# Output projection of a decoder layer as three fp32r products with split operands, and a new order of the loads around it

**Trace summary.** How to read it: one execution, slowest core, us unless ns; L and a number is a source line. 1 busy time by engine, 2 the same in 40 slices (tenths; PEclk the granted TensorE clock), 3 DMA queues, 4 the chain that set the end, 5 groups by cost and what they waited for, 6 DMA issues and landing times.

```text
span 950.1 us, 12260 instructions
## 1 busy us (share of the span) xinstructions
PE 871.8 (92%) x4355; PEld 684.5 (72%) x4355; DVE 639.0 (67%) x1002; ACT 449.2 (47%) x642; POOL 308.4 (32%) x179
## 2 busy tenths in 40 slices
PE   4599999999999999999999999699999999999940
PEld 4377777787778877787778456688888888888830
DVE  4637655385354834473474347769999999999958
ACT  1244554514463354523544011427886886876710
POOL 0425334453538635477444232440000000000034
PEclk9889999999999999999999999799999999999985
DMA  8935347244643555437645741949999999999753
GB/s 295 338 116 180 115 143 244 91 131 146 220 168 110 147 185 204 149 90 234 205 149 199 272 155 35 408 153 380 398 397 402 399 397 399 401 397 398 300 179 130
DMA packets 134981, 224.68 MB, mean 236 GB/s; under 512 B 8852, under 2 KB 70664, under 8 KB 134684
## 3 DMA queue, kind: packets, MB, share of 16 engines
q1 hardware_dynamic: 127884, 198.99, 59.7%
q10 hardware_dynamic: 4752, 16.78, 4.5%
q0 software_dynamic: 2304, 8.39, 2.4%
HBM read 209.16 MB, written 23.17 MB: 245 GB/s over the span
## 4 chain that ended last, share of the span: by engine, by line
PE 62%; DVE 15%; issue 10%; POOL 7%; SPq 3%; ACT 2%; DMA 1%; POOLq 0%; DVEq 0%; ACTq 0%
PE sc_both L902 6%; PE sc_both L904 6%; PE sc_both L903 6%; PE pj_both L798 6%; PE pj_both L656 4%; PE pj_both L658 4%; PE pj_both L657 4%; PE bank L934 3%; PE bank L935 3%; PE bank L936 3%; DVE arena L1293 2%; POOL arena L1704 2%; DVE best L1291 2%; DVE w_lo L1550 2%; POOL wlo L1681 2%
## 5 line engine op out<-in xcount | busy, mean ns | idle before, releaser
L1681 POOL TENSOR_TENSOR wlo<-arena,whi 128x1024 fp32r<-128x1024 f32 x64 | 154.0, 2410 | 232.0 <-ACT whi L995 217.2
L656 PE MATMUL pj_both<-h_hi,whi 128*128 128x512 f32 x448 | 180.1, 402 | 3.1 <-POOL wlo L1681 2.1
L658 PE MATMUL pj_both<-h_hi,wlo 128*128 128x512 f32 x448 | 174.8, 390 | 0.0
L657 PE MATMUL pj_both<-h_lo,whi 128*128 128x512 f32 x448 | 174.6, 390 | 0.0
L1550 DVE TENSOR_TENSOR w_lo<-arena,w_hi_u 128x1024 fp32r<-128x1024 f32 x96 | 120.9, 1307 | 1.8 <-ACT w_hi_u L1122 1.8
L1550 DVE TENSOR_TENSOR w_lo<-arena,w_hi_g 128x1024 fp32r<-128x1024 f32 x96 | 112.1, 1217 | 3.0 <-ACT w_hi_g L1122 3.0
L1782 POOL DMA_INDIRECT arena<-y_slots,slot_i x8 | 8.9, 1109 | 288.3 <-DMA y_slots<-soft 286.5
L656 PEld LDWEIGHTS pj_both<-h_hi,whi 128*128 128x128 f32 x448 | 84.1, 188 | 24.7 <-issue 6.6
L904 PE MATMUL sc_both<-w_lo,hs_hi 128*128 128x512 f32 x256 | 100.0, 391 | 0.0
L1122 ACT ACTIVATE w_hi_g<-arena 128x1024 fp32r<-128x1024 f32 x96 | 95.2, 1056 | 8.4 <-issue 8.4
L1122 ACT ACTIVATE w_hi_u<-arena 128x1024 fp32r<-128x1024 f32 x96 | 95.3, 1055 | 4.9 <-DVE soft L1570 3.4
(11 more groups left out here) (224 smaller groups left out, 1615.0 us busy)
## 6 DMA issues: line engine op xcount, KB each, us to landing
arena<-in_w_exp_gate SPq DMA_DIRECT2D x16, 2048.0 KB, 15.4
arena<-in_w_exp_up SPq DMA_DIRECT2D x16, 2048.0 KB, 16.4
arena<-in_w_exp_down SPq DMA_DIRECT2D x16, 2048.0 KB, 15.7
arena<-in_w_ada SPq DMA_DIRECT2D x48, 512.0 KB, 5.2
arena<-in_w_merge_gate SPq DMA_DIRECT2D x32, 512.0 KB, 3.8
arena<-in_w_in SPq DMA_DIRECT2D x28, 512.0 KB, 4.2
arena<-row_bias SPq DMA_DIRECT2D x16, 640.0 KB, 5.5
x_slots<-in_x SPq DMA_DIRECT2D x16, 512.0 KB, 5.0
```

The lines of the kernel that those rows point to most:

```text
L656: pe.matmul(ps[:], whi[:, slot, k, :], h_hi[:, k, :], start=(k == 0), stop=False)
L657: pe.matmul(ps[:], whi[:, slot, k, :], h_lo[:, k, :], start=False, stop=False)
L658: mm = pe.matmul(ps[:], wlo[:, slot, k, :], h_hi[:, k, :], start=False, stop=(k == KC - 1))
L1681: pool.tensor_tensor(wlo[:, slot], raw[:, slot], whi[:, slot].bitcast(F32), ALU.subtract).then_inc(lo_r, 1)
```

**Timings so far.**

| What | Value |
|---|---|
| median of three runs | 954.52 us |
| profiled execution, own time | 951.93 us |
| profiled execution, span | 950.1 us |
| mean granted TensorE clock | 0.968 of full speed |
| TensorE, VectorE, ScalarE, GpSimd busy | 92%, 67%, 47%, 32% of the span |
| first and last matmul of the output projection (line 798) | 528.1 and 588.9 us |
| granted clock 513.2 to 516.6 us / 516.6 to 589.5 us | 0.53 / 0.99 to 1.00 |
| x of the residual (line 510) issued, VectorE's wait for it ends | 530.0, 539.8 us |
| transfers from 590 to 619 us | 342 to 429 GB/s |
| first read of sorted rows issued (line 1103) | 622.6 us |
| first product of expert 0 (line 902) | 630.9 us |

**Computes.**

```python
for m, o in enumerate((o_a, o_b, o_c, o_d)):
    gate = jax.nn.sigmoid(h @ w_merge_gate[l, m])
    term = gate * (o.reshape(B, S, MIX_WIDTH) @ w_branch[l, m])
    mixed = term if mixed is None else mixed + term
y = mixed @ w_out[l]
x = _layer_norm(DN_ALPHA * x + g1 * y, ln1_g[l], ln1_b[l])

h2 = x * (1.0 + sc2) + sh2
y2 = _grouped_moe(h2, w_router, b_router, w_gate, w_up, w_down)
x = _layer_norm(DN_ALPHA * x + g2 * y2, ln2_g[l], ln2_b[l])
```

**Patch.** W_out and mixedT are each split into a high and a low fp32r part, and the projection becomes three fp32r products for each k instead of one fp32 matmul. ScalarE makes the high parts, alternating one chunk of mixedT and one piece of W_out; VectorE subtracts to get the low parts, mixedT's within the last mixer's loop and W_out's behind it. The parts lie where expert 0's gate and up weights are loaded, so these two loads move behind the last product of the projection; expert 0's down weights are loaded ahead of it. The load of x for the residual is issued ahead of the rows and of the router's inputs, and VectorE waits for these only before the choice of experts.

```diff
             sp.wait_ge(pj_full, PJ_END)
+            sp.wait_ge(pj_free[0], PJ_END // 2)
+            sp.wait_ge(pj_free[1], PJ_END // 2)
+            sp.dma_start(tokens[:], x_dram).then_inc(xres_in, 16)
             for row, name in enumerate(("ln1_g", "ln1_b")):
...
-            sp.wait_ge(pj_free[0], PJ_END // 2)
-            sp.wait_ge(pj_free[1], PJ_END // 2)
-            sp.dma_start(tokens[:], x_dram).then_inc(xres_in, 16)
...
+            down_load(0, 0)
+            sp.wait_ge(pj_full, PJ_END + 8)
+            gate_load(0, 0)
+            up_load(0, 0)
             sp.wait_ge(late_out, 16)
             sp.dma_start(bc[:, 1], ada_rows[3].partition_broadcast(P)).then_inc(g2_in, 16)
-            gate_load(0, 0)
-            up_load(0, 0)
-            down_load(0, 0)
-            sp.wait_ge(pj_full, PJ_END + 8)
             gate_load(1, 1)
...
             def out_proj(t, half):
-                if t == 0:
-                    pe.wait_ge(out_in[half], 16)
                 ps = take(PJ_END + 2 * t + half)
+                token = slice(t * P, t * P + P)
                 for k in range(KC):
-                    mm = pe.matmul(ps[:], mixedT[:, k, t * P:t * P + P], w_o[:, half, k, :],
-                                   start=(k == 0), stop=(k == KC - 1))
+                    if t == 0:
+                        if half == 0:
+                            pe.wait_ge(mix_lo_r, k + 1)
+                        pe.wait_ge(wo_lo_r, 4 * half + k // 2 + 1)
+                    hi = wo_hi[4 * half + k // 2][:, k % 2, :]
+                    pe.matmul(ps[:], mix_hi[:, k, token], hi, start=(k == 0), stop=False)
+                    pe.matmul(ps[:], mix_lo[:, k, token], hi, start=False, stop=False)
+                    mm = pe.matmul(ps[:], mix_hi[:, k, token], w_o_lo[:, half, k, :], start=False, stop=(k == KC - 1))
                 mm.then_inc(pj_full, 1)
...
             mixer(3, last=True)
+            for c in range(KC):
+                act.wait_ge(mixed_r, KC * (MIXERS - 2) + c + 1)
+                act.activation(mix_hi[:, c, :], mixedT[:, c, :], ACT.Copy).then_inc(mix_hi_r, 1)
+                act.wait_ge(out_in[c // 4], 16)
+                if c == 6:
+                    act.wait_ge(cond_r, 3)
+                act.activation(wo_hi[c][:], w_o[:, c // 4, 2 * (c % 4):2 * (c % 4) + 2, :], ACT.Copy).then_inc(wo_hi_r, 1)
             act.wait_ge(cond_full, 2)
             act.wait_ge(ada_out, 16)
             act.activation(stage[0:KC, :], tr_ps[0][0:KC, 0:P], ACT.Copy).then_inc(cond_rows, 1)
...
                     dve.tensor_tensor(gated[:, c % 2, :], pj[c % 2][:], gates[:, c, :], ALU.mult).then_inc(pj_free[c % 2], 1)
-                if n:
+                    if isinstance(n, int) and n == MIXERS - 1 and c >= 3:
+                        mix_lower(c - 3)
+                if n and n < MIXERS - 1:
                     dve.wait_ge(mixed_r, KC * n)
+
+            def mix_lower(c):
+                dve.wait_ge(mix_hi_r, c + 1)
+                dve.tensor_tensor(mix_lo[:, c, :], mixedT[:, c, :], mix_hi[:, c, :].bitcast(F32), ALU.subtract).then_inc(mix_lo_r, 1)
...
             dve.wait_ge(ada2_r, MIXERS)
+            for c in range(KC - 3, KC):
+                mix_lower(c)
+            for u in range(KC):
+                dve.wait_ge(wo_hi_r, u + 1)
+                raw_u = w_o[:, u // 4, 2 * (u % 4):2 * (u % 4) + 2, :]
+                dve.tensor_tensor(w_o_lo[:, u // 4, 2 * (u % 4):2 * (u % 4) + 2, :], raw_u, wo_hi[u][:].bitcast(F32),
+                                  ALU.subtract).then_inc(wo_lo_r, 1)
...
-            dve.wait_ge(post_in, 16 * 6)
             dve.wait_ge(xres_in, 16)
...
             for t in range(ST - 1):
                 residual(t)
+            dve.wait_ge(post_in, 16 * 6)
             choose(0)
             residual(ST - 1)
             place(0)
```

More of the change, by code:

```diff
@@ L168, in build @@
         qi_lo = [nc.alloc_sbuf_tensor_at(f"qi_lo{i}", [P, KC, P], F32R, offset=bc_at + 4096 * i) for i in range(CH0)]
+        w_o_lo = nc.alloc_sbuf_tensor_at("w_o_lo", [P, 2, KC, 512], F32R, offset=arena_at + 16 * 1024)
+        wo_hi_at = [arena_at, arena_at + 4096, arena_at + 72 * 1024, arena_at + 76 * 1024,
+                    arena_at + 48 * 1024, arena_at + 52 * 1024, kiT_at + 12 * 1024, bc_at + 4096]
+        wo_hi = [nc.alloc_sbuf_tensor_at(f"wo_hi{u}", [P, 2, 512], F32R, offset=at) for u, at in enumerate(wo_hi_at)]
+        mix_hi = nc.alloc_sbuf_tensor_at("mix_hi", [P, KC, S], F32R, offset=arena_at + 56 * 1024)
+        mix_lo = nc.alloc_sbuf_tensor_at("mix_lo", [P, KC, S], F32R, offset=mixed_at)
         sel_silu = room[:, 3072:3584]
@@ L259, in build @@
         out_in = [sem("out_in0"), sem("out_in1")]
+        wo_hi_r = sem("wo_hi_r")
+        wo_lo_r = sem("wo_lo_r")
+        mix_hi_r = sem("mix_hi_r")
+        mix_lo_r = sem("mix_lo_r")
         qi_in = sem("qi_in")
```

**Outcome.** The edit cost 0.53% of the run time.

| | Before | Changed |
|---|---|---|
| median of five runs | 952.97 us | 958.55 us |
| lowest and highest | 951.66, 954.55 | 956.59, 960.15 |
| ratio, 95% interval | 1 | 1.0053 (1.0037 to 1.0070) |
| profiled execution, own time | 951.93 us | 956.82 us |
| span | 950.1 us | 955.0 us |

The change makes the kernel 5.6 us slower.

What follows compares the result with a forecast made beforehand. TensorE was taken as the bound around the change. Eight halves save about 11 us, the projection ends about 4 earlier, 2 reach the last tile, 1 to 1.5 are given back: about 0.7 faster, 953.8 us, between 949.8 and 957.8.

Steps and rivals of the forecast that it cites:

- the term for what the late loads give back: Expert 0's gate and up loads, 4 MB, starting behind the projection: 1 to 1.5 us of the gain lost.
- The saturation: Transfers at about 400 GB/s until 619 us stay saturated some 8 us longer, over last scatters and first sorted-row reads.
- The rival that the prediction named for the other side: Scatters and first reads slowed by the whole queue, 5 us instead of 1.5: 957.6 us; slower by over 0.3% had 0.23.
- A half of 5.5 us: Output projection on TensorE: a half of 8 k falls from 6.87 to about 5.5 us with three fp32r products.
- The first product's start: Projection's first product waits for split operands: begins near 532.7 us, 4.6 us later than before.
- half clock: After TensorE idles about 6.6 us before the projection, half speed for some microseconds would cost another 1.5 us.
- The projection ended: TensorE ends the output projection about 4 us earlier.
- 2 us gained at the last tile: The last tile's residual on VectorE, second half, begins near 587.5 instead of 589.56 us: 2 us gained.

**Why the prediction was wrong.**

The forecast was 953.8 us, 0.7 us faster; the changed kernel came out 5.6 us slower (958.55 against 952.97), by a ratio of 1.0053 (1.0037 to 1.0070), beyond the range's upper end of 957.8.

**The main cause** is the move of expert 0's gate and up weights, 4 MB, behind the projection. Moved alone, with the projection still one fp32 matmul, these loads cost 5.8 us (958.54 against 952.72 us). With them still late and the split in place, but expert 1's 6 MB held until the first read of the sorted rows had landed, the kernel took 952.54 us. The time was lost in two small transfers that stand in the chain to the first expert product: from the issue of the last scatter of rows to its landing it took 8.3 us before, 11.8 in the changed kernel and 5.1 with the hold; the read of the first 512 KB of sorted rows 3.5, 5.6 and 3.6 us. In the changed kernel the transfers ran at 387 to 415 GB/s right through both, where before they had fallen to 112 GB/s from 620 to 625 us.

This fits what the Trainium skill's page "DMA: Bandwidth & Descriptors", section "Issuing engines are not separate DMA queues", states: transfers started by different engines end up on the same 16 DMA engines and interleave. The trace agrees: the read was issued by ScalarE and the weights by SyncE, and the read took 5.6 us beside the weights against 3.5 without them.

**The step that failed** is the term for what the late loads give back: "I take 1 to 1.5 us for it". No row stood behind this size, and it measured about 6 us. The prediction had the direction right: it saw that the transfers would stay saturated over the last scatters and the first reads. It had both sizes too low. Times here and below are counted from the last product of the last mixer, since executions differ ahead of it. The saturation was to last some 8 us longer; the last of expert 1's weights landed 12.5 us later (105.7 against 93.2). And the chain paid nearly all of its own delay: the first read landed 6.1 us later in the changed kernel than before, and the first expert product began 6.3 us later. There was little slack to absorb it: before, ScalarE had the high part of the read rows ready at 628.3 us of its trace and VectorE took it up at 629.7, so 1.4 us were to spare. What this slack saved went again to the clock: TensorE had waited 5.7 us for the read and then ran at 0.58 of the clock from 630.5 to 635.75 us, the transposes of the rows took 1.97 us in place of 1.09, and the fillers behind them held the first product some 0.6 us beyond its last operand. The rival that the prediction named for the other side, scatters and reads slowed by the whole queue, with 5 us for this term and 957.6 us for the kernel, is close to what happened; it had been held for the less likely one.

**The split itself, step by step.** A half of 5.5 us was forecast and about 5.6 measured (6.87 before); a product of fp32r stands in the chain with 0.23 us and fp32's pair of passes with 0.86, a ratio of 3.7. The Trainium skill's page "FP8 and Floating Point Precision", section "TensorE Precision Notes", has true fp32 as four passes through the array, and the trace is near it. The first product's start was forecast 4.6 us later and came 4.7 us later. TensorE then ran at half clock, 0.50 granted from 531.1 to 535.0 us after 6.73 us without work, as the prediction had allowed for. The projection ended about 3 us earlier, where 4 was forecast. These terms held or nearly held; they do not explain the loss.

**A second step that failed**: the prediction had 2 us gained at the last tile. Its normalised rows were 1.4 us earlier, and nothing of that reached the scatters of rows, which the prediction did not foresee. TensorE now finished so early that it waited 2.1 us (0.6 before) for these rows behind its fillers, matmuls on a tile of ones that keep it at work; the granted clock over the next 7 us was 0.59 in place of 1.00, and fillers and router took 5.61 us in place of 3.05. The count behind the router won 0.6 us back, at full clock in place of half, and the last scatter was issued 0.4 us later than before. With expert 1's loads held and the fillers raised from 16 to 24 the clock stayed at 1.00 and the scatter was issued 1.5 us earlier than in the kernel before. So the split as written shows no gain up to the first expert product: with the hold alone that product, which VectorE's low halves of the weights then held, began 0.5 us later than before, and the kernel took 952.54 us against 952.72.

What stays open is the split's worth in a kernel without both faults. With the hold and the longer fillers it took 952.20 us (ratio to before 0.9989, 0.9972 to 1.0006): in the trace the first expert product came 1.5 us earlier, and the time from there to the end was 321.2 us in place of 319.2. Of these 2.0 us 1.6 were lost at the far end, in the last expert's last products, at 0.75 of the clock where the kernel before had 1.00; that stretch also ran slow when only the loads were moved and nothing was held, so the hold is not shown to be its cause. Against the kernel before with the same hold (954.21 us) the changed kernel with it is 1.7 us faster, but the traces put that lead behind the first expert product, in the clock of the kernel before. A hold that is shorter was not tried.

**What to carry to other kernels.**

When memory for a new operand pushes a bulk load later, look at which small transfers that load will then overlap: a 512 KB read on the critical chain costs its time in the queue's company (5.6 to 7.8 us here), not alone (3.5 us). Count the slack of that chain row by row before pricing it; here a wait that VectorE ended hid 1.4 us of a delay of 6. And a product made shorter makes TensorE wait longer for the next engine (2.1 us in place of 0.6 here), which the clock can take back; fillers sized for the old time need sizing again.

**What was not expected of the hardware.**

In the kernel before, holding back 6 MB of loads so that scatter and read landed early (5.1 and 3.5 us) made it 1.5 us slower (954.21 us, ratio 1.0021, 1.0004 to 1.0038). In its trace the fillers ran out, TensorE idled 4.6 us, and its first expert products ran at a granted clock of 0.52 from 630 to 635 us. In the changed kernel with the same hold it had idled 3.4 us at that place and the clock stayed at 1.00. That the fall is what cost the 1.5 us is likely and not shown: the last expert's products ran at a lower clock in that trace as well (0.64 from 912.4 to 920.3 us).

The length of a wait alone did not decide the clock. After a wait of 2.1 us for the last tile's rows it was 0.58 and 0.59 over the next 7 us in both traces that have this wait. Ahead of the last expert's last products TensorE waited 2.21 us in all six traces; the clock then stayed at 1.00 in the kernel before and in the changed kernel, and was 0.62 to 0.75 over those products in the four others.
